# A recurrent mixer with its 16 units in another order, one piece of the recurrence per unit

## What was changed

The order of the 16 units is another: the first gate group comes at place 5, the second at place 8, and y units 4 and 5 are the last two. The pieces of the recurrence no longer stand behind conditions in a loop over order0, but are written out one after the other, and ScalarE's list and VectorE's list are no longer alike. y_pair becomes take_and_finish and gelu, called apart. products(ns) is split into product(n) and, on VectorE, product_low(n), which stands a unit later. The number and size of the matrix products is the same.

```diff
@@ -255,8 +255,8 @@
             return w[k0 * P:(k0 + nk) * P, c0:c0 + nc_].rearrange("(k p) n -> p k n", p=P)
 
         w_in = a["a_w_in"][0]
-        order0 = [("x", 0), ("x", 1), ("y", 0), ("x", 2), ("y", 1), ("x", 3), ("y", 2), ("g", 0), ("g", 1),
-                  ("x", 4), ("y", 3), ("x", 5), ("y", 4), ("g", 2), ("g", 3), ("y", 5)]
+        order0 = [("x", 0), ("x", 1), ("y", 0), ("x", 2), ("g", 0), ("x", 3), ("y", 1), ("g", 1), ("x", 4),
+                  ("y", 2), ("x", 5), ("y", 3), ("g", 2), ("g", 3), ("y", 4), ("y", 5)]
         for kind, n in order0:
             if kind == "g":
                 U[(kind, n)] = len(units)
@@ -1331,8 +1331,7 @@
                        scale=v_("convw", c)).then_inc(sig["tap0"], 1)
                 late.append(n)
 
-            def y_pair(n):
-                take_and_finish(("y", n))
+            def gelu(n):
                 bank = rnn_bank(rnn_place[("y", n, 0)])
                 act.wait_ge(sig["unit_used"], U[("y", n)] + 1)
                 act.wait_ge(sig["xc_ready"], n + 1)
@@ -1368,49 +1367,57 @@
                 act.wait_ge(sig["sq_in"], g + 1)
                 fn(rr[:, cs, :], rr[:, cs, :], ACT.Sqrt).then_inc(sig["sqrts"], 1)
 
-            def products(ns):
-                for n in ns:
-                    pair = slice(2 * n, 2 * n + 2)
-                    act.wait_ge(sig["made"], n + 1)
-                    act.wait_ge(sig["unit_used"], U[("g", (2 * n + 1) // 3)] + 1)
-                    act.copy(ch[:, pair, :], yy[:, pair, :]).then_inc(sig["p_round"], 1)
-
-            for kind, n in order0:
-                if kind == "x":
-                    input_pair(n)
-                elif kind == "y":
-                    y_pair(n)
-                else:
-                    gate_group(n)
-                if (kind, n) == ("x", 1):
-                    k = own.step(fn(cc[:, 1, :], vec[:, VEC["lam"]:VEC["lam"] + NR], ACT.Abs))
-                    act.wait_ge(own.sem, k)
-                    k = own.step(fn(cc[:, 1, :], cc[:, 1, :], ACT.Exp, scale=-1.0))
-                    act.wait_ge(own.sem, k)
-                    fn(cc[:, 1, :], cc[:, 1, :], ACT.Ln, bias=1.0).then_inc(sig["lam_log"], 1)
-                elif (kind, n) == ("x", 4):
-                    recurrence_exp(0)
-                elif (kind, n) == ("y", 3):
-                    recurrence_exp(1)
-                elif (kind, n) == ("x", 5):
-                    recurrence_scan(0)
-                    recurrence_scan(1)
-                elif (kind, n) == ("g", 2):
-                    products((0, 1))
-                elif (kind, n) == ("g", 3):
-                    products((2,))
-                elif (kind, n) == ("y", 5):
-                    recurrence_exp(2)
+            def product(n):
+                pair = slice(2 * n, 2 * n + 2)
+                act.wait_ge(sig["made"], n + 1)
+                act.wait_ge(sig["unit_used"], U[("g", (2 * n + 1) // 3)] + 1)
+                act.copy(ch[:, pair, :], yy[:, pair, :]).then_inc(sig["p_round"], 1)
+
+            input_pair(0)
+            input_pair(1)
+            k = own.step(fn(cc[:, 1, :], vec[:, VEC["lam"]:VEC["lam"] + NR], ACT.Abs))
+            act.wait_ge(own.sem, k)
+            k = own.step(fn(cc[:, 1, :], cc[:, 1, :], ACT.Exp, scale=-1.0))
+            act.wait_ge(own.sem, k)
+            fn(cc[:, 1, :], cc[:, 1, :], ACT.Ln, bias=1.0).then_inc(sig["lam_log"], 1)
+            take_and_finish(("y", 0))
+            gelu(0)
+            input_pair(2)
+            gate_group(0)
+            input_pair(3)
+            take_and_finish(("y", 1))
+            recurrence_exp(0)
+            gelu(1)
+            gate_group(1)
+            input_pair(4)
+            recurrence_exp(1)
+            take_and_finish(("y", 2))
+            recurrence_scan(0)
+            recurrence_scan(1)
+            gelu(2)
+            input_pair(5)
+            take_and_finish(("y", 3))
+            gelu(3)
+            gate_group(2)
+            product(0)
+            gate_group(3)
+            product(1)
+            split_ahead(("y", 4))
+            recurrence_exp(2)
+            recurrence_exp(3)
+            product(2)
+            split_ahead(("y", 5))
+            recurrence_scan(2)
+            recurrence_scan(3)
+            gelu(4)
+            gelu(5)
             for u6 in range(6):
                 split_ahead(("rnn_out", u6))
                 if u6 == 0:
-                    recurrence_exp(3)
-                    recurrence_scan(2)
-                    recurrence_scan(3)
+                    product(3)
                 elif u6 == 1:
-                    products((3,))
-                elif u6 == 2:
-                    products((4, 5))
+                    product(4)
+                    product(5)
 
 
             transition(0, 0, "g01")
@@ -1871,55 +1878,67 @@
                     scan_at[c] = own.step(dve.tensor_tensor_scan(rr[:, c, :], xc[:, c, :], ii[:, c, :], 0.0, ALU.mult,
                                                                  ALU.add))
 
-            def products(ns):
-                pairs = [slice(2 * n, 2 * n + 2) for n in ns]
-                for n, pair in zip(ns, pairs):
-                    dve.wait_ge(sig["gelu"], n + 1)
-                    dve.wait_ge(own.sem, scan_at[2 * n + 1])
-                    tt(yy[:, pair, :], yy[:, pair, :], rr[:, pair, :], ALU.mult).then_inc(sig["made"], 1)
-                for n, pair in zip(ns, pairs):
-                    dve.wait_ge(sig["p_round"], n + 1)
-                    tt(cl[:, pair, :], yy[:, pair, :], ch[:, pair, :].bitcast(F32),
-                       ALU.subtract).then_inc(sig["p_ready"], 1)
-
-            for kind, n in order0:
-                if kind == "x":
-                    input_pair(n)
-                elif kind == "y":
-                    take_and_finish((kind, n))
-                else:
-                    gate_group(n)
-                if (kind, n) == ("x", 1):
-                    dve.wait_ge(s_vec, 16)
-                    k = own.step(ts(cc[:, 2, :], vec[:, VEC["lam"]:VEC["lam"] + NR], -1.0, 0.0, ALU.mult, ALU.max))
-                    dve.wait_ge(sig["lam_log"], 1)
-                    dve.wait_ge(own.sem, k)
-                    k = own.step(tt(cc[:, 3, :], cc[:, 1, :], cc[:, 2, :], ALU.add))
-                    dve.wait_ge(own.sem, k)
-                    ts(cc[:, 0, :], cc[:, 3, :], -8.0, None, ALU.mult).then_inc(sig["decay"], 1)
-                elif (kind, n) == ("x", 4):
-                    recurrence_exp(0)
-                elif (kind, n) == ("y", 3):
-                    recurrence_exp(1)
-                elif (kind, n) == ("x", 5):
-                    recurrence_scan(0)
-                    recurrence_scan(1)
-                elif (kind, n) == ("g", 2):
-                    products((0, 1))
-                elif (kind, n) == ("g", 3):
-                    products((2,))
-                elif (kind, n) == ("y", 5):
-                    recurrence_exp(2)
+            def product(n):
+                pair = slice(2 * n, 2 * n + 2)
+                dve.wait_ge(sig["gelu"], n + 1)
+                dve.wait_ge(own.sem, scan_at[2 * n + 1])
+                tt(yy[:, pair, :], yy[:, pair, :], rr[:, pair, :], ALU.mult).then_inc(sig["made"], 1)
+
+            def product_low(n):
+                pair = slice(2 * n, 2 * n + 2)
+                dve.wait_ge(sig["p_round"], n + 1)
+                tt(cl[:, pair, :], yy[:, pair, :], ch[:, pair, :].bitcast(F32), ALU.subtract).then_inc(sig["p_ready"], 1)
+
+            input_pair(0)
+            input_pair(1)
+            dve.wait_ge(s_vec, 16)
+            k = own.step(ts(cc[:, 2, :], vec[:, VEC["lam"]:VEC["lam"] + NR], -1.0, 0.0, ALU.mult, ALU.max))
+            dve.wait_ge(sig["lam_log"], 1)
+            dve.wait_ge(own.sem, k)
+            k = own.step(tt(cc[:, 3, :], cc[:, 1, :], cc[:, 2, :], ALU.add))
+            dve.wait_ge(own.sem, k)
+            ts(cc[:, 0, :], cc[:, 3, :], -8.0, None, ALU.mult).then_inc(sig["decay"], 1)
+            take_and_finish(("y", 0))
+            input_pair(2)
+            gate_group(0)
+            input_pair(3)
+            take_and_finish(("y", 1))
+            recurrence_exp(0)
+            gate_group(1)
+            input_pair(4)
+            recurrence_exp(1)
+            take_and_finish(("y", 2))
+            recurrence_scan(0)
+            input_pair(5)
+            take_and_finish(("y", 3))
+            recurrence_scan(1)
+            take_and_finish(("g", 2))
+            product(0)
+            gate_group(2)
+            take_and_finish(("g", 3))
+            product(1)
+            gate_group(3)
+            product_low(0)
+            split_ahead(("y", 4))
+            product_low(1)
+            product(2)
+            recurrence_exp(2)
+            recurrence_exp(3)
+            split_ahead(("y", 5))
+            product_low(2)
+            recurrence_scan(2)
             for u6 in range(6):
                 split_ahead(("rnn_out", u6), 1 if u6 == 5 else 2)
```

(10 more changed lines are left out.)

## The program it belongs to

```python
def rglru_mixer(h, w_in, conv_w, conv_b, w_ra, b_ra, w_ix, b_ix, lam, w_out):
    B, S, _ = h.shape
    u = h @ w_in
    xb, yb = u[..., :D_RNN], u[..., D_RNN:]
    y = jax.nn.gelu(yb)
    xc = lax.conv_general_dilated(xb, conv_w[:, None, :], ...) + conv_b      # 4 taps along time
    xg = xc.reshape(B, S, N_RNN_BLOCKS, RNN_BLOCK)                            # 16 blocks of 96
    r = jax.nn.sigmoid(jnp.einsum('bsni,nij->bsnj', xg, w_ra) + b_ra).reshape(B, S, D_RNN)
    i = jax.nn.sigmoid(jnp.einsum('bsni,nij->bsnj', xg, w_ix) + b_ix).reshape(B, S, D_RNN)
    log_a = -RGLRU_C * r * jax.nn.softplus(-lam)
    a = jnp.exp(log_a)
    bx = jnp.sqrt(-jnp.expm1(2.0 * log_a)) * (i * xc)
    hs = scan over time of  h = a_t * h + bx_t
    return (hs * y) @ w_out
```

## The kernel as it stood

| what | value |
|---|---|
| median of three runs | 1181.76 us |
| the profiled execution's own time | 1184.72 us |
| its span, first to last instruction | 1182.9 us |
| TensorE matmul busy | 1113.3 us, 94% of the span |
| VectorE, ScalarE busy | 711.1 us (60%), 590.9 us (50%) |
| chain that ended last | TensorE 81%, VectorE 9%, ScalarE 6%, issue 3% |
| mean granted TensorE clock | 0.970 |

### One profiled run, no edit

How to read it: one execution, slowest core, us unless ns; L and a number is a source line. 1 busy time by engine, 2 the same in 40 slices (tenths; PEclk the granted TensorE clock), 3 DMA queues, 4 the chain that set the end, 5 groups by cost and what they waited for, 6 DMA issues and landing times.

```text
span 1182.9 us, 15719 instructions
## 1 busy us (share of the span) xinstructions
PE 1113.3 (94%) x6382; PEld 965.1 (82%) x6382; DVE 711.1 (60%) x938; ACT 590.9 (50%) x834; POOL 29.2 (2%) x42
## 2 busy tenths in 40 slices
PE   5998799999999999998999999999998897999996
PEld 5997578888888888776788888897787886999995
DVE  5768655444558764775565555576564577555555
ACT  6688654443456452653544444544477343444441
POOL 0110010000000000000100000000000101000000
PEclk9999899999999998999999999999898898999998
DMA  9444455556545664001575565463333453665530
GB/s 295 129 128 142 143 185 178 178 178 213 179 141 155 187 217 143 1 1 38 162 253 181 174 213 180 142 220 135 108 109 108 142 184 137 192 197 185 174 140 36
DMA packets 128488, 183.53 MB, mean 155 GB/s; under 512 B 8688, under 2 KB 101040, under 8 KB 128288
## 3 DMA queue, kind: packets, MB, share of 16 engines
q1 hardware_dynamic: 126896, 178.08, 46.2%
q0 software_dynamic: 1232, 4.08, 1.2%
q10 hardware_dynamic: 288, 0.36, 0.1%
HBM read 181.45 MB, written 1.05 MB: 154 GB/s over the span
## 4 chain that ended last, share of the span: by engine, by line
PE 81%; DVE 9%; ACT 6%; issue 3%; DMA 1%; POOL 0%; POOLq 0%; SPq 0%; ACTq 0%; DVEq 0%
PE bank L538 77%; PE bank L541 4%; DVE wlo L1693 3%; ACT whi L1203 2%; ACT L1192 1%; DVE xres L1699 1%; DMA raw<-in_a_w_in 1%; ACT work L1192 1%; DVE rr L1871 1%; ACT pb L1192 0%; DVE ii L1693 0%; DVE gT L1693 0%; DVE bn L2453 0%; DVE work L1693 0%; ACT xc L1192 0%
## 5 line engine op out<-in xcount | busy, mean ns | idle before, releaser
L1693 DVE TENSOR_TENSOR wlo<-raw,whi 128x2048 fp32r<-128x2048 f32 (+2 forms) x173 | 391.5, 2268 | 163.7 <-ACT whi L1203 162.6
L1203 ACT CAST whi<-raw 128x2048 fp32r<-128x2048 f32 (+2 forms) x173 | 326.2, 1893 | 90.1 <-PE bank L538 89.6
L538 PE MATMUL bank<-whi,xth 128*128 128x512 f32 (+1 forms) x512 | 202.4, 399 | 6.5 <-DVE work L1699 3.9
L538 PE MATMUL bank<-xth,whi 128*128 128x256 f32 x704 | 205.4, 292 | 0.9 <-issue 0.8
L538 PE MATMUL bank<-xtl,whi 128*128 128x256 f32 x704 | 203.3, 289 | 0.0
L538 PE MATMUL bank<-xth,wlo 128*128 128x256 f32 x704 | 203.0, 288 | 0.0
L538 PE MATMUL bank<-wlo,xth 128*128 128x512 f32 (+1 forms) x512 | 197.6, 390 | 0.0
L538 PEld LDWEIGHTS bank<-xth,whi 128*128 128x128 f32 x704 | 139.4, 198 | 2.2 <-issue 1.6
L538 PE MATMUL bank<-whi,xtl 128*128 128x512 f32 (+1 forms) x512 | 139.9, 391 | 0.0
L538 PEld LDWEIGHTS bank<-xtl,whi 128*128 128x128 f32 x704 | 139.3, 198 | 0.6
L538 PEld LDWEIGHTS bank<-xth,wlo 128*128 128x128 f32 x704 | 139.1, 198 | 0.0
(11 more groups left out here) (249 smaller groups left out, 1347.1 us busy)
## 6 DMA issues: line engine op xcount, KB each, us to landing
raw<-in_ffn_w_gu SPq DMA_DIRECT2D x88, 512.0 KB, 5.0
raw<-in_w_ff SPq DMA_DIRECT2D x32, 1024.0 KB, 5.2
raw<-in_ffn_w_down SPq DMA_DIRECT2D x22, 1024.0 KB, 5.0
raw<-in_w_in SPq DMA_DIRECT2D x20, 1024.0 KB, 5.1
raw<-in_a_w_in SPq DMA_DIRECT2D x12, 1024.0 KB, 7.4
raw<-in_a_w_out SPq DMA_DIRECT2D x6, 1024.0 KB, 4.9
raw<-in_kv_w SPq DMA_DIRECT2D x6, 1024.0 KB, 5.3
raw<-in_b_w_q SPq DMA_DIRECT2D x6, 1024.0 KB, 6.2
```

The source lines that it names most:

```text
L538: return pe.matmul(out_, lhs, rhs, start=start, stop=stop, skip_group_check=True)
L1203: act.copy(whi[u % N_SPLIT][0:np_, 0:n], raw[u % N_RAW][0:np_, 0:n]).then_inc(sig["rounded"], 1)
L1693: return dve.tensor_tensor(out_, x, y, op)
```

## On the chip

The kernel needs nearly the same time, 0.31% less.

The changed kernel took 1178.43 us (median of 17 runs) against 1182.22 us for the kernel before, in runs on the same chip: ratio 0.9969 with a 95% interval of 0.9954 to 0.9984, so 3.7 us less (1.9 to 5.4). The profiled executions took 1181.37 us (span 1179.6) and 1184.72 us (span 1182.9), a difference of 3.35. The forecast was 3.4 us faster. Of the changed kernel's executions that are in this ratio one took 1172.73 us and the others 1177.0 to 1181.4, so the profiled one is the slowest of them. The profiled one of the kernel before, at 1184.72, is 2.5 us above its median as well.

A forecast was written before the change was run, and what follows sets the result against it. TensorE was taken to bound the kernel, only its mixer stops being winnable. Replacing them with one 10.6 us stop starts the feed-forward part at 153.9 for 157.3; median 1181.76 less 3.4 gives 1178.4 us, range 1174.5 to 1183.3.

The forecast's parts named there:

- Where the time could come from: TensorE in the recurrent mixer: stops of 5.11, 0.80 and 6.05 us plus 1.5 and 2.3 us at half clock, 15.8 us.
- Parts 1 and 2, the walk: Mixer units through y5: TensorE ends y5 at 106.9; ScalarE and VectorE keep up with margins of 0.4 to 0.8 us.
- Part 3, the wait for bank 3: First rnn_out unit waits for gelu 4, reader of y4's bank, until 117.5: one TensorE stop of 10.6 us.
- Part 4, behind it: The rnn_out units: 6.05 and 0.80 us stops go, one clock penalty stays; feed-forward part starts at 153.9, 3.4 us earlier.
- The cross-check by the stops: Mixer gain counted again: 1.4 us less idle, 1.5 less at half clock, together 2.9; the 0.5 left is rounding.
- Part 5: Small edits: memset meeting VectorE's first pass taken as 0, else 1.9 us; another meeting, 1.3 us about 66, harmless.
- rival C: VectorE's first pass loses against POOL's memset at 14.1: gain only 1.5 us, 1180.3 us; chance 9%.
- The table switch: ScalarE's table loads: 1.28 us each kept; an added 1.38 us drain would end gelu 4 12.4 us later.
- E: Each of nine ScalarE table switches costs another 1.28 us waiting for an empty engine: 11.5 us later, 1189.9 us; chance 1%.
- nothing behind it changes: The kernel behind the recurrent mixer keeps its time, so the mixer's 3.4 us gain is the whole kernel's gain.

The follow-up runs named there:

- e_best: e_banks with rnn_out unit 1's weights handled earlier, product 3's rounding and gelus 4 and 5 later on ScalarE; 1167.27 us, ratio 0.9868 to the kernel before.
- e_banks: The changed kernel with the mixer's banks handed out one place further round, so y4 and y5 have banks 4 and 5; 1173.75 us, ratio 0.9915 to before.
- e_warm: The changed kernel with 84 unused matmuls on TensorE filling the stop ahead of the wait for gelu 4; 1174.64 us, ratio 0.9905 to the kernel before.
- e_shift20: The changed kernel with 20 unused matmuls ahead of rnn_out unit 1, moving everything behind them; 1179.86 us, ratio 0.9965 to the kernel before.
- e_order: The kernel before with the new order of the 16 units alone, recurrence pieces in clumps and gelus at their y units; 1171.37 us, ratio 0.9880 to before.

## Review

### Why the prediction came out as it did

- **Where the time could come from.** Three stops and two spells of the lower clock, 15.8 us. e_best recovered 14.0 of them. Right.
- **Parts 1 and 2, the walk.** ScalarE's rounding for g2 was put at 81.5 and came at 81.54, that for y5 96.2 and 96.29, that for the first rnn_out unit 101.6 and 101.69. No stop at g2, g3, y4 or y5, as said. Starts of like pieces, taken from the trace of before, carried through 60 us of two engines with an error of 0.1 us.
- **Part 3, the wait for bank 3.** 117.5 and 10.6 us were said, 117.97 and 10.86 measured; e_banks shows the cause. Of the 0.47 us, 0.22 are there at the gelu's end (117.72 for 117.5), of the size by which this execution began later (14.74 for 14.54); 0.25 us pass from there to TensorE's first product, for which the walk had 0.02.
- **Part 4, behind it.** No stop at rnn_out unit 3, as said. The six units took 35.98 us where 36.4 was said, because the penalty at the lower clock was put at 2.3 and is 1.85 (e_warm). This small miss and that of part 3 cancel: mixer end 153.95 for 153.9, closer than its parts, which is luck. The cross-check by the stops gave 2.9 for 3.4 and put the 0.5 down to rounding. With measured values it gives 11.96 - 10.86 = 1.1 less idle and 3.8 - 1.85 = 1.95 less at the lower clock, less the 0.2 of the later start, again 2.9 for 3.34. So the difference is not rounding of the walk; where it lies was not settled.
- **Part 5.** POOL's memset did not catch VectorE's first pass, and took longer itself. VectorE's rows, as in the earlier trace rows, then POOL's:

```profile
14.20 0.48 DVE L1703 TENSOR_SCALAR work<-xres,rstd 128x512 f32<-128x512 f32 x1
...
66.72 1.65 DVE L1703 TENSOR_SCALAR rr<-rr,cc 128x256 f32<-128x256 f32 x1
```

```profile
14.35 2.09 POOL L497 MEMSET raw<- 128x2048 f32 x1 [3.98 <-DVE wlo L1700]
```

  It started 0.15 us behind the pass and took 2.09 us in place of the 1.81 of the next one, at 30.19, so the later one waited: rival C falls. The 1.3 us expected about 66 came, as 1.65 us for 0.35 at 66.72, and no stop of TensorE followed from them. The Trainium skill (SBUF — State Buffer, "Who interferes with whom") has the first to start hold the ports, and both meetings agree with it.
- **The table switch.** ScalarE's piece from 96.29 to 117.12 holds three loads of 1.28 us, each with the next piece 0.01 to 0.02 us behind it, and ended where 1.28 us each put it, within 0.3 us. The drain of 1.38 us that the Trainium skill (ScalarE: Activation LUTs, "What ACT_TABLE_LOAD costs") adds is not seen in any of them, so E falls.
- **The step that failed: "nothing behind it changes".** It held for the two profiled executions (1025.61 and 1025.65 us), and so the total came out. It is not a property of the change, and that it held is luck: the two executions met the same clock in all three stretches, as at the stop 14.46 us behind the mixer's end, where e_banks and e_shift20 met no fall. All seven experiments had a rest that was shorter in the profile, by 1.4 to 7.2 us; by the medians the estimates lie from 3.2 us below to 1.3 above that of the changed kernel. The range of 1174.5 to 1183.3 was built on the mixer alone and had no term for it. One execution of the changed kernel, at 1172.73, does lie outside it, and 153.95 + 1018.4 (e_order's rest) + 1.8 would be 1174.2, just outside too.

### What to carry to other kernels

When an order is changed in a kernel that hands out banks or buffers by position, work out anew who the last reader of each is and where it stands in its engine's list; a reader that was early can end up last. When pieces are moved to the end of a busy list, what they release matters more than how long they take. And before a gain of some tenths of a per cent is put down to an edit, compare the stretches that the edit doesn't touch, and see where the profiled execution lies among the others of its kernel.

### What the runs showed of the hardware

- In the mixer short stops cost almost as much clock as a long one. After stops of TensorE of 2.21, 2.63, 2.96, 3.65 and 10.86 us, the work lost at the lower clock was 0.31 x 5.46 = 1.7, 1.5, 1.7, 0.36 x 4.78 = 1.7 and 2.1 us. The three of 0.37 to 0.76 us in e_best cost none. Two short stops in place of a long one (e_banks) win the idle time but pay for the clock twice.
- Whether a stop costs anything can differ with no change in the stop or in the work around it: the same stop of 1.96 us was followed by 12.3 us at a clock of 0.86 in seven kernels and of 1.00 in two.
- Over the second stretch of the rest, with the same instructions, the granted clock was 0.96, 0.97 or 0.98 and the time 519.2, 515.7 or 515.1 us (before, e_shift20, e_order). In the nine profiled executions the part behind the mixer took from 1018.4 to 1025.7 us. That is 0.6% of the kernel, three times what was taken as the bound for no change.
- Filling a stop with matmuls of no use kept the clock at 1.00 and paid 1.85 us between the first rnn_out product and the mixer's end (34.13 for 35.98), in a place where TensorE had nothing else to do.
